# An encoder layer on eight cores: own buffers for the first weight chunks and tokens, another first eviction, and gate weights behind the first reloads

## The chip, the cores and the metric

The kernel is one program that runs on all 8 cores of one Trainium2 chip, each core on its own 10,240 of the 81,920 tokens; the cores exchange nothing. A core has five engines with a program each: TensorE (PE, matrix products into PSUM), VectorE (DVE), ScalarE (ACT), GpSimd (POOL) and SyncE (SP). SP, ACT and POOL also issue DMAs. The metric is device time in microseconds (us) of the slowest of the eight cores.

## The reference

An encoder layer is applied to ten sequences of 8192 tokens with 1024 features. Cut to what matters here:

```python
ada = jnp.einsum('bd,de->be', jax.nn.silu(c), w_ada) + b_ada        # (.., 3072)
shift, scale, gate = jnp.split(ada[:, None, :], 3, axis=-1)
h = rms_norm(x, g_pre) * (1 + scale) + shift
proj = jnp.einsum('bsd,de->bse', h, w_in)
qa, ka, va, za, qb, kb, vb, zb, ga, gb = jnp.split(proj, cuts, axis=-1)
oa = neighbourhood_attention(qa, ka, va, na_rpb) * jax.nn.silu(za)
ob = sliding_window_attention(qb, kb, vb, sw_sink) * jax.nn.silu(zb)
merged = (jax.nn.sigmoid(ga) * (oa @ w_pa) + jax.nn.sigmoid(gb) * (ob @ w_pb))
y = jnp.einsum('bsd,de->bse', merged, w_out)
return x + gate * rms_norm(y, g_post)
```

(The reshapes to heads are left out.) Scale and shift are needed before the first projection; the gate only when the first output rows are finished.

## The kernel before

A core owns 20 blocks of 512 tokens and keeps everything of a block in SBUF. `work_order` writes one list of items for all engines by hand; each engine walks the list in order and does its share of each item. The names: `X` loads an x tile of 128 tokens, `NS` and `NC` are the two ACT steps of its norm (square with sum, scaled copy to `xn`), `T` turns a quarter of a block with TensorE and evicts it, scaled and shifted, to `hT`; `KA VA QA KB VB QB` are projections, `Z` and `G` the gates' projections, `P` and `Y` the output products, `qk` and `pv` the attention steps. `("gate", 0, 0)` and `("gate", 0, 1)` multiply the third part of `w_ada`, which gives the output gate of all sequences; DVE finishes it in `gp8`, SP stores it to `ggd` in DRAM and loads it, broadcast, as `GG`.

**The start.** The first two parts of `w_ada` come as eight chunks of 128 x 2048 into three buffers `wst` that lie in `hT`; SP waits for TensorE before it reuses one. TensorE multiplies each chunk with `siluT` (L619), turns block 0 behind chunk 3 (L535), and after a few small steps (L629, DVE L943 to L953) the scales `mod` are ready. Of blocks 0 and 1, DVE evicts the odd quarters (L985) and ACT the even ones (L759). x tiles go through two buffers `xs`.

**Weights.** All weights lie in DRAM in 32 bits and are used in 16. `DIRECT` units (KA, VA, KVB, QA, QB, ZA, ZB) are loaded and cast by POOL (L1078) into one of four slots of `wbuf`, used for blocks 0 and 1, and written back by SP (L1149) as 16-bit copies. The H units (gates' and output products' weights) and OUT units are cast from DRAM to DRAM by POOL (`casts`, L1140). From then on SP reloads units from the 16-bit copies (L1156), each when the unit four places before it in `wbuf` has been used:

```python
e.wait_ge(s_fill, C.unit_end[units[j - NW]])
if j - NW < n_direct:
    e.wait_ge(d_cv[units[j - NW][0]], 16)
if k <= 2:
    e.wait_ge(d_cv[nm], 16)
e.dma_start(out=wbuf[:, j % NW, 0:8 * U_W[nm]], in_=w_bf[nm])
```

Between the write-backs and the first reload SP issues the gate weights `gst` (L1175), eight tiles of 128 x 1024 in buffers that are idle at that time (`xr`, `t1`, `GG`, `m12`, `mT`). SP's DMAs are served in the order of issue from one queue, ACT's and POOL's from queues of their own, all by the same 16 DMA engines.

## Time and profile before

| what | us |
|---|---|
| median of the runs | 2672.95 |
| lowest and highest of the 3 runs | 2663.5, 3041.84 |
| the profiled execution | 2662.01 |
| its span (slowest core, core 0) | 2660.5 |
| spans of the other seven cores | 2632.1 to 2653.3 |
| TensorE busy in the span | 2520.3 (95%) |
| VectorE busy | 1466.8 (55%) |
| ScalarE busy | 1341.9 (50%) |

The span runs from the first to the last instruction of a core; the profiled execution's own time lies 1.5 us above it. The granted clock is the TensorE clock that the chip allowed, as a share of 2.4 GHz: 0.981 to 0.985 in the mean on every core, with 0.5 (1.2 GHz) where TensorE had been idle. A wait is told by the engine that waited and by what ended the wait.

### The profile page before, as it was taken

The numbers are of one execution on the slowest core, as the hardware profiler recorded it, in microseconds if no ns is written. First come the engines' busy times: TensorE is split into PE (matmuls) and PEld (weight loads), VectorE is DVE, ScalarE is ACT, GpSimd is POOL, SyncE is SP. The second block draws the span as 40 slices with busy tenths as digits, with TensorE's granted clock in tenths as the row PEclk, the third lists the DMA queues.
The fourth block names the chain that finished last, engine by engine and source line by source line (L and its number), as shares of the span: only waits on it lengthen the run. The fifth ranks groups of instructions, "written<-read, shape, count | busy, mean of one in ns | idle before, by whom it ended". The sixth has DMA issues, their size and how long they took to land.

```text
span 2660.5 us, 57768 instructions; the slowest of 8 cores (2632.1 to 2660.5 us)
## 1 busy us (share of the span) xinstructions
PE 2520.3 (95%) x18764; PEld 1349.7 (51%) x19080; DVE 1466.8 (55%) x2799; ACT 1341.9 (50%) x2180; POOL 445.1 (17%) x672
## 2 busy tenths in 40 slices
PE   5766999999999999999999999999999999999997
PEld 1332455564555554555645555545556446556443
DVE  1452454666655556665555566655456665554773
ACT  3351555555555555555555555555555555555442
POOL 0010212111121212121211112121212121111122
PEclk8887999999999999999999999999999999999999
DMA  9798645455554636364555555463636455544444
GB/s 259 170 215 130 204 147 197 155 187 169 173 184 159 211 138 217 138 217 153 197 167 175 171 179 182 160 207 135 230 126 217 152 190 173 179 171 162 160 166 143
DMA packets 90669, 469.70 MB, mean 177 GB/s; under 512 B 10936, under 2 KB 10936, under 8 KB 67792
## 3 DMA queue, kind: packets, MB, share of 16 engines
q1 hardware_dynamic: 53760, 322.84, 36.3%
q0 software_dynamic: 24528, 99.10, 13.6%
q10 hardware_dynamic: 12096, 44.05, 4.8%
q8 instruction: 168, 2.75, 0.4%
q14 instruction: 117, 0.96, 0.1%
HBM read 432.36 MB, written 57.18 MB: 184 GB/s over the span
## 4 chain that ended last, share of the span: by engine, by line
PE 85%; DMA 5%; issue 3%; DVE 3%; ACT 2%; another core or an unknown queue 1%; POOL 0%; SPq 0%; DVEq 0%; ACTq 0%; POOLq 0%
PE MM L519 28%; PE MM L524 13%; PE MM L680 11%; PE MM L690 8%; PE MM L509 6%; PE MM L502 6%; PE S L565 3%; PE OB L600 3%; PE S L572 2%; PE OB L611 2%; DMA wbuf<-bf_QA 1%; ACT PT L806 1%; PE MM L535 1%; PE MM L545 1%; DMA xs<-xe 1%
## 5 line engine op out<-in xcount | busy, mean ns | idle before, releaser
L519 PE MATMUL MM<-hT,wbuf 128*128 128x512 bf16 x3447 | 826.6, 381 | 22.8 <-DMA wbuf<-bf_QA 8.6
L806 ACT ACTIVATE PT<-S 128x1024 bf16<-128x1024 f32 (+1 forms) x560 | 539.3, 963 | 311.1 <-PE S L572 185.8
L784 ACT ACTIVATE th<-MM 128x512 f32<-128x512 f32 x480 | 288.9, 602 | 484.6 <-PE MM L519 340.0
L519 PEld LDWEIGHTS MM<-hT,wbuf 128*128 128x128 bf16 x3584 | 323.6, 98 | 381.6 <-issue 54.9
L524 PE MATMUL MM<-hT,wbuf 128*128 128x256 bf16 x3072 | 367.4, 273 | 1.8 <-ACT hT L759 1.8
L524 PEld LDWEIGHTS MM<-hT,wbuf 128*128 128x128 bf16 x3072 | 288.3, 98 | 53.7 <-issue 18.9
L1117 POOL TENSOR_TENSOR mT<-m 128x512 bf16<-128x512 f32 x160 | 203.4, 1271 | 637.5 <-DVE m L1017 570.0
L680 PE MATMUL MM<-oT,wbuf 128*128 128x512 bf16 x1203 | 296.7, 381 | 7.5 <-issue 3.0
L690 PE MATMUL MM<-wbuf,mT 128*128 128x512 bf16 x1222 | 295.9, 379 | 5.8 <-DVE t L1027 2.1
L843 DVE TENSOR_TENSOR PT<-PT,TS 128x1024 bf16<-128x1024 bf16 x230 | 166.0, 722 | 242.9 <-ACT PT L806 242.7
L1017 DVE SCALAR_TENSOR_TENSOR m<-th,MM 128x512 f32<-128x512 f32 x320 | 214.5, 685 | 105.5 <-PE MM L680 103.0
L867 DVE TENSOR_TENSOR PT<-PT,TN 128x768 bf16<-128x768 bf16 (+1 forms) x160 | 111.6, 698 | 222.1 <-ACT PT L806 221.2
L509 PE MATMUL MM<-hT,wbuf 128*128 128x512 bf16 x816 | 197.8, 386 | 31.2 <-ACT hT L759 16.3
L690 PEld LDWEIGHTS MM<-wbuf,mT 128*128 128x128 bf16 x1280 | 114.5, 98 | 133.9 <-issue 18.7
L794 ACT ACTIVATE ysq<-MM 128x512 bf16<-128x512 f32 x160 | 95.6, 597 | 166.4 <-PE MM L690 162.7
L680 PEld LDWEIGHTS MM<-oT,wbuf 128*128 128x128 bf16 x1280 | 112.2, 98 | 127.6 <-issue 19.8
L502 PE MATMUL MM<-wbuf,hT 128*128 128x512 bf16 x652 | 152.8, 383 | 15.7 <-DMA wbuf<-bf_VA 14.4
L1008 DVE SCALAR_TENSOR_TENSOR sz<-th,MM 128x512 bf16<-128x512 f32 x160 | 109.8, 686 | 94.8 <-ACT th L784 93.7
L600 PEld LDWEIGHTS OB<-VA,PT 128*128 128x128 bf16 x2560 | 123.3, 98 | 65.2 <-issue 12.7
L863 DVE SCALAR_TENSOR_TENSOR PT<-PT,small,TN 128x768 bf16<-128x768 bf16 (+1 forms) x80 | 96.2, 1203 | 94.2 <-ACT PT L806 94.2
L1126 POOL TENSOR_SCALAR small<-small 128x1 f32<-128x1 f32 x80 | 25.3, 316 | 729.4 <-ACT ysq L794 728.0
L1027 DVE TENSOR_TENSOR t<-MM,GG 128x512 f32<-128x512 f32 x160 | 110.2, 690 | 62.5 <-ACT ysq L794 56.2
(102 smaller groups left out, 2550.6 us busy)
## 6 DMA issues: line engine op xcount, KB each, us to landing
wbuf<-bf_H SPq DMA_DIRECT2D x160, 768.0 KB, 6.0
xs<-xe ACTq DMA_DIRECT2D x84, 512.0 KB, 7.1
xr<-xe POOLq DMA_DIRECT2D x80, 512.0 KB, 5.6
wbuf<-bf_OUT SPq DMA_DIRECT2D x40, 1024.0 KB, 5.8
y<-xr POOLq DMA_DIRECT2D x80, 512.0 KB, 4.0
wbuf<-bf_QA SPq DMA_DIRECT2D x19, 1024.0 KB, 6.8
wbuf<-bf_KA SPq DMA_DIRECT2D x19, 1024.0 KB, 6.0
wbuf<-bf_VA SPq DMA_DIRECT2D x19, 1024.0 KB, 6.0
```

The source lines that it names most:

```text
L502: m = e.matmul(bank[:, :], lhsT=lhs(kc), rhs=w[:, kc, :], start=(kc == 0), stop=(kc == 7))
L509: m = e.matmul(bank[:, :], lhsT=w[:, kc, c0:c0 + 128], rhs=hT[:, kc, o:o + 512], start=(kc == 0), stop=(kc == 7))
L519: m = e.matmul(bank[:, :], lhsT=w[:, kc, c0:c0 + 128], rhs=hT[:, kc, o:o + 512], start=(kc == 0), stop=(kc == 7))
L524: m = e.matmul(bank[:, a:a + 256], lhsT=w[:, kc, c0:c0 + 128], rhs=block_tokens(k, kc, a, a + 256), start=(kc == 0), stop=(kc == 7))
L600: m = e.matmul(OB[u % 2][:, j * 65:(j + 1) * 65], lhsT=pt[:, (j % 2) * 2 + j // 2, q:q + 128], rhs=VA[:, (k + g) % 2, b, 4 * x + j, :], st ...
L680: m = e.matmul(bank[:, :], lhsT=w[:, pi * 4 + c, 256:384], rhs=oT[:, k % 2, pi * 4 + c, :], start=(c == 0), stop=(c == 3))
L690: m = e.matmul(bank[:, :], lhsT=mT[:, kc, t * 128:(t + 1) * 128], rhs=w[:, kc, :], start=(kc == 0), stop=(kc == 7))
L784: e.activation(out=th[:, i % 2, :], in_=bank[:, :], func=AF.Tanh, scale=0.5).then_inc(s_th, 1)
L806: e.activation(out=pt, in_=sc, func=AF.Exp).then_inc(s_exp, 1)
L843: e.tensor_tensor(out=pt, in0=pt, in1=TS[:, y, :], op=ALU.mult).then_inc(s_p, 1)
L1017: e.scalar_tensor_tensor(out=m12[:, pi, :], in0=th[:, i % 2, :], scalar=1.0, in1=bank[:, :], op0=ALU.add, op1=ALU.mult).then_inc(s_m, 1)
L1117: e.tensor_tensor(out=mT[:, fc, :], in0=m12[:, 0, :], in1=m12[:, 1, :], op=ALU.add).then_inc(s_mT, 1)
```

## The change

It has four parts.

1. **Buffers.** Each of the eight chunks of `w_ada` has a buffer of its own (in `hT`, `mT`, `KA`, slot 3 of `wbuf`, `oT`), and so has each of the eight x tiles of blocks 0 and 1 (`xb`: `xs`, `xr`, `t1`, `GG`, `m12`). SP issues all chunks without a wait, with the table constants `cst` behind the second; ACT issues four x tiles at its start and four after chunk 3 is multiplied. Six small constant loads become one (`cin`, kept in `small`). The tables' sources (`cb`, `rp`) are loaded after the last chunk has been multiplied, since they lie where chunks were. POOL's load of KA waits for three chunks instead of four.
2. **Eviction.** `by_dve`: DVE evicts all four quarters of block 0, and the odd ones of block 1 as before. In the list, `T` of block 0 now stands ahead of the norms of block 1.
3. **Gate weights.** SP reloads QA, KA and VA first, and issues the gate weights behind them. The two gate items move from the end of the fills of k = 0 to the place behind `Z` of kind 0 of k = 1; with them moves the store to `ggd`, and `GG` is loaded ahead of OUT0 instead of H0. DVE waits for the store before the first `turn` of k = 1, POOL waits for the gates before it loads into `xr`.
4. **Casts.** With the gate items gone from there, the casts of H6 and H7 hang on `("KB", 2)` and those of OUT on `("QB", 1, 0)`.

```diff
-    order += norm_items(0) + [("tables", 12), ("tables", 13), ("tables", 14)] + norm_items(1)
-    order += four("T", 0) + four("KA", 0) + four("T", 1) + four("KA", 1)
+    order += norm_items(0) + [("tables", 12), ("tables", 13), ("tables", 14)] + four("T", 0) + norm_items(1)
+    order += four("KA", 0) + four("T", 1) + four("KA", 1)
...
         fills += four("QB", k) + z_items(k, 0)
+        if k == 1:
+            fills += [("gate", 0, 0), ("gate", 0, 1)]
...
-        fills += out_items(k - 1) if k > 0 else [("gate", 0, 0), ("gate", 0, 1)]
+        fills += out_items(k - 1) if k > 0 else []
...
+def by_dve(item):
+
+    return item[1] == 0 or item[1] == 1 and item[2] % 2 == 1
...
-        e.dma_start(out=xs[:, 0, :], in_=xe[0:128, :]).then_inc(d_x[0], 16)
-        e.dma_start(out=xs[:, 1, :], in_=xe[128:256, :]).then_inc(d_x[1], 16)
-        e.wait_ge(d_const, N_CONST)
+        for n in range(4):
+            e.dma_start(out=xb[n], in_=xe[n * 128:(n + 1) * 128, :]).then_inc(d_xb[n], 16)
+        e.wait_ge(d_const, 16)
...
-                if k == 1 and item[2] == 0:
-                    e.wait_ge(s_adamm, 5)
-                if n >= 2:
+                if n == 4:
+                    e.wait_ge(s_adamm, 4)
+                if 4 <= n < 8:
+                    e.dma_start(out=xb[n], in_=xe[n * 128:(n + 1) * 128, :]).then_inc(d_xb[n], 16)
+                if n >= 8:
...
+                if k == 1:
+                    e.wait_ge(d_ggd, 16)
...
-                 ("gate", 0, 0): ("H6", "H7"), ("gate", 0, 1): ("OUT0", "OUT1")}
+                 ("KB", 2): ("H6", "H7"), ("QB", 1, 0): ("OUT0", "OUT1")}
...
-                    e.wait_ge(s_adamm, 4)
+                    e.wait_ge(s_adamm, 3)
                     load_direct(0)
...
+        e.dma_start(out=small[:, SM_IN:SM_END], in_=cin).then_inc(d_const, 16)
         for kc in range(8):
-            if kc >= 3:
-                e.wait_ge(s_adamm, kc - 2)
-            e.dma_start(out=wst[:, kc % 3, :], in_=wada_r[:, kc, 0:2048]).then_inc(d_wst[kc % 3], 16)
+            e.dma_start(out=wst[kc], in_=wada_r[:, kc, 0:2048]).then_inc(d_wst[kc], 16)
+            if kc == 1:
+                e.dma_start(out=ca[:, 0:N_CA], in_=cst[:, 0:N_CA]).then_inc(d_cst, 16)
+        e.wait_ge(s_adamm, 11)
...
         for j in range(n_direct):
             load_unit(j)
+        for j in range(n_direct, n_direct + 3):
+            load_unit(j)
         e.wait_ge(s_tab, tab_end)
...
+        e.wait_ge(s_xn, 8)
         for kc in range(8):
             e.dma_start(out=gst[kc], in_=wada_r[:, kc, 2048:3072]).then_inc(d_gst, 16)
-        for j in range(n_direct, len(units)):
+        for j in range(n_direct + 3, len(units)):
             nm, k = units[j]
-            if nm == "H0" and k % 4 == 0:
+            if nm == "H3" and k == 0:
+                e.wait_ge(s_ggrow, 3)
+                e.dma_start(out=ggd, in_=gp8[:, 0, :]).then_inc(d_ggd, 16)
+            if nm == "OUT0" and k % 4 == 0:
```

How this moves instructions is seen at four places. In the rows, an engine's instructions stand in their order, with the line of the kernel's file and the shape.

SP, from the last write-backs to the reload of KVB, before (`bf_` are the 16-bit copies; the `w_ada` rows are the gate weights):

```order
L1149 DMA bf_ZA<-wbuf 128x4096
L1149 DMA bf_ZB<-wbuf 128x4096
L1172 DMA oT<-b_gate 8x1024
L1173 DMA oT<-g_post 8x1024
L1175 DMA xr<-w_ada 128x1024 x3
L1175 DMA t<-w_ada 128x1024
L1175 DMA GG<-w_ada 128x1024
L1175 DMA m<-w_ada 128x1024
L1175 DMA mT<-w_ada 128x1024 x2
L1156 DMA wbuf<-bf_QA 128x4096
L1156 DMA wbuf<-bf_KA 128x4096
L1156 DMA wbuf<-bf_VA 128x4096
```

and now:

```order
L1164 DMA bf_ZB<-wbuf 128x4096
L1171 DMA wbuf<-bf_QA 128x4096
L1171 DMA wbuf<-bf_KA 128x4096
L1171 DMA wbuf<-bf_VA 128x4096
L1187 DMA oT<-b_gate 8x1024
L1188 DMA oT<-g_post 8x1024
L1191 DMA xr<-w_ada 128x1024 x3
L1191 DMA t<-w_ada 128x1024
L1191 DMA GG<-w_ada 128x1024
L1191 DMA m<-w_ada 128x1024
L1191 DMA mT<-w_ada 128x1024 x2
L1171 DMA wbuf<-bf_KVB 128x2048
```

The eight gate weight tiles moved from ahead of three reloads to behind them, directly ahead of KVB's.

ACT, from the norms of block 1 to the second four casts of KA, before (`xn<-xs` are norm steps, `hT<-MM` the evictions of turned tokens):

```order
L741 ACTIVATE xn,small<-xs 128x1024
L747 ACTIVATE xn<-xs,small 128x1024
L759 ACTIVATE hT<-MM,mod 128x512 x4
L773 CAST KA<-MM 128x512 x4
L759 ACTIVATE hT<-MM,mod 128x512 x4
L773 CAST KA<-MM 128x512 x4
```

and now:

```order
L738 DMA m<-xe 128x1024
L751 ACTIVATE xn,small<-xr 128x1024
L757 ACTIVATE xn<-xr,small 128x1024
L751 ACTIVATE xn,small<-t 128x1024
L757 ACTIVATE xn<-t,small 128x1024
L751 ACTIVATE xn,small<-GG 128x1024
L757 ACTIVATE xn<-GG,small 128x1024
L751 ACTIVATE xn,small<-m 128x1024
L757 ACTIVATE xn<-m,small 128x1024
L784 CAST KA<-MM 128x512 x4
L770 ACTIVATE hT<-MM,mod 128x512 x4
L784 CAST KA<-MM 128x512 x4
```

The four evictions of block 0 behind the norms are gone from ACT; in DVE's list `hT<-MM,mod 128x512` stands twelve times in a row instead of eight.

POOL, at the casts, before (`bf_H<-w_H` and `bf_OUT<-w_OUT` are the casts, the others small steps of norms of blocks 2 and 3):

```order
L1103 TENSOR_TENSOR small<-small 128x1
L1140 DMA bf_H<-w_H 32x12288 x8
L1140 DMA bf_OUT<-w_OUT 32x16384 x2
L1100 TENSOR_SCALAR small<-small 128x1
L1103 TENSOR_TENSOR small<-small 128x1
```

and now:

```order
L1116 TENSOR_TENSOR small<-small 128x1
L1155 DMA bf_H<-w_H 32x12288 x8
L1113 TENSOR_SCALAR small<-small 128x1
L1116 TENSOR_TENSOR small<-small 128x1
L1155 DMA bf_OUT<-w_OUT 32x16384 x2
```

The two OUT casts moved behind the first norm of block 3; the eight H casts stay together behind the last norm of block 2.

TensorE, from the end of the k = 0 steps to the first projections of k = 1, now (`MM<-hT,wbuf 128x512 x8` on L514 is KB, `MM<-wbuf,hT 128x128 x32` is VB, L524 is QB and Z, L570 and L577 are scores):

```order
L507 MATMUL MM<-wbuf,hT 128x512 x8
L570 MATMUL S<-QA,KA 128x192 x4
L514 MATMUL MM<-hT,wbuf 128x512 x8
L616 MATMUL OB<-VB,PT 128x65 x8
L668 MATMUL MM<-wbuf,hT 128x128 x32
L570 MATMUL S<-QA,KA 128x192 x4
L524 MATMUL MM<-hT,wbuf 128x512 x8
```

and before:

```order
L642 MATMUL MM<-m,siluT 8x512
L642 MATMUL MM<-mT,siluT 8x512 x2
L565 MATMUL S<-QA,KA 128x192 x4
L509 MATMUL MM<-hT,wbuf 128x512 x8
L611 MATMUL OB<-VB,PT 128x65 x8
L663 MATMUL MM<-wbuf,hT 128x128 x32
L565 MATMUL S<-QA,KA 128x192 x4
L519 MATMUL MM<-hT,wbuf 128x512 x8
```

The gate products (L642, sixteen in two groups) no longer stand ahead of KB; they come behind four QB and four Z projections of k = 1.

## Rows read from the trace of the kernel before

**Rows 1.** Waits of TensorE, 0 to 300 us: line, releaser: us, times, longest.

```profile
PE S L619 <- DMA hT<-w_ada: 25.7, 4, 15.3
PE MM L509 <- ACT hT L759: 16.3, 2, 14.1
PE MM L502 <- DMA wbuf<-bf_VA: 14.4, 1, 14.4
PE MM L509 <- DMA wbuf<-bf_KA: 13.7, 1, 13.7
PE MM L519 <- DMA wbuf<-bf_QA: 8.6, 1, 8.6
```

**Rows 2.** TensorE from 300 us on: stretch, busy (count), granted clock, DMA share, GB/s.

```profile
300.00:2660.00 2360.00, 2311.78 (x17539) 1.00 0.52 175
```

**Rows 3.** TensorE in time: start, us, line, what, count, [idle before <-releaser].

```profile
15.27 3.44 PE L619 MATMUL S<-hT,siluT 128*8 128x512 f32 x4 [15.27 <-DMA hT<-w_ada]
...
20.25 1.88 PE L619 MATMUL S<-hT,siluT 128*8 128x512 f32 x4
...
53.76 3.57 PE L619 MATMUL S<-hT,siluT 128*8 128x512 f32 x4 [9.09 <-DMA hT<-w_ada]
...
80.52 8.23 PE L509 MATMUL MM<-hT,wbuf 128*128 128x512 bf16 x31 [14.07 <-ACT hT L759]
88.58 1.95 PE L535 MATMUL MM<-idb,xn 128*128 128x128 bf16 x32
```

**Rows 4.** First evictions of turned tokens, DVE and ACT in time.

```profile
67.76 1.90 DVE L985 TENSOR_SCALAR hT<-MM,mod 128x512 bf16<-128x512 bf16 x4 [0.18 <-DVE mod L953]
...
76.91 2.77 ACT L759 ACTIVATE hT<-MM,mod 128x512 bf16<-128x512 bf16 x4
```

**Rows 5.** Stretch 10 to 30 us (last: clock, DMA share, GB/s); ACT's fifth norm.

```profile
10.00:30.00 20.00, 14.11 (x29) 2.71 (x30) 1.24 (x8) 11.54 (x21) 2.98 (x8) 1.00 0.93 306
...
53.87 1.06 ACT L741 ACTIVATE xn<-xs 128x1024 bf16<-128x1024 f32 x1 [20.01 <-DMA xs<-xe]
```

**Rows 6.** SP's queue in time: gate weights, reloads of QA and VA.

```profile
137.21 2.44 SPq L1175 DMA_DIRECT2D xr<-w_ada  x3
...
144.57 0.69 SPq L1156 DMA_DIRECT2D wbuf<-bf_QA  x1
...
150.97 0.32 SPq L1156 DMA_DIRECT2D wbuf<-bf_VA  x1
```

**Rows 7.** DMA queues, 160:250, then 137:158: packets, MB, share (q1 SP, q0 POOL).

```profile
q0 software_dynamic: 469, 8.39, 79.9%
q1 hardware_dynamic: 601, 3.78, 16.9%
...
q1 hardware_dynamic: 1183, 4.75, 77.1%
```

**Rows 8.** Casts: durations, first and last start; landing; issue row (median to landing).

```profile
L1140 POOL DMA_DIRECT2D bf_H<-w_H x8: 493/501/578, 158.2 to 161.7; - x8
L1140 POOL DMA_DIRECT2D bf_OUT<-w_OUT x2: 501/501/501, 162.1 to 162.6; - x2
...
DMA to landing us min/median/max: 14.0/50.6/88.9
...
bf_H<-w_H POOLq DMA_DIRECT2D x8, 768.0 KB, 43.2
```

**Rows 9.** TensorE in time: first gate, next step, KB of block 2, H1.

```profile
247.64 2.74 PE L642 MATMUL MM<-xr,siluT 128*8 128x512 f32 x6
...
254.61 0.42 PE L611 MATMUL OB<-VB,PT 128*128 128x65 bf16 x8
...
264.83 1.67 PE L509 MATMUL MM<-hT,wbuf 128*128 128x512 bf16 x7 [0.16 <-issue]
...
291.32 1.89 PE L519 MATMUL MM<-hT,wbuf 128*128 128x512 bf16 x7
```

**Rows 10.** Core 2, TensorE in time at its reload of QB.

```profile
245.46 3.57 PE L519 MATMUL MM<-hT,wbuf 128*128 128x512 bf16 x8 [14.88 <-DMA wbuf<-bf_QB]
```

More of the change, by code:

```diff
@@ L70, in norm_items @@
 def norm_items(j):
-    out = [("X", j, 0), ("X", j, 1)]
+    out = [("X", j, t) for t in range(4)]
     for t in range(4):
         out += [("NS", j, t), ("NC", j, t)]
-        if t + 2 < 4:
-            out.append(("X", j, t + 2))
     return out
@@ L248, in __init__ @@
             if what == "T":
-                n_hT += (0 if item[1] < 2 and item[2] % 2 else 2) * len(halves(item[1], n_tb))
-                self.hT[item] = n_hT
+                if by_dve(item):
+                    n_hTd += 2
+                    self.hT[item] = n_hTd
+                else:
+                    n_hT += 2 * len(halves(item[1], n_tb))
+                    self.hT[item] = n_hT
             if what == "Z":
@@ L391, in build @@
     d_const, d_cst, d_rp = sem("d_const"), sem("d_cst"), sem("d_rp")
-    d_wst = [sem("d_wst%d" % s) for s in range(3)]
+    d_wst = [sem("d_wst%d" % s) for s in range(8)]
+    d_xb = [sem("d_xb%d" % n) for n in range(8)]
     d_x = [sem("d_x0"), sem("d_x1")]
@@ L483, in bank_of @@
             if n >= NMM:
-                before = C.filled[n - NMM]
-                if before[0] == "T" and before[1] < 2 and before[2] % 2:
-                    e.wait_ge(s_hTd, 4 * before[1] + before[2] + 1)
-                else:
-                    e.wait_ge(*emptied(before))
+                e.wait_ge(*emptied(C.filled[n - NMM]))
             return MM[n % NMM]
@@ L653, in pe_prog @@
             elif what in ("QA", "QB"):
-                if what == "QA" and item[2] == 0:
+                if what == "QA" and item[2] == 0 and k > 0:
                     e.wait_ge(s_hT, C.hT["T", k + 1, 3])
@@ L750, in act_prog @@
                 q = item[2]
-                if k == 0 and q == 0:
+                if by_dve(item):
+                    continue
+                if k == 1 and q == 0:
                     e.wait_ge(s_mod, 2)
-                if k >= 2 or q % 2 == 0:
-                    bank = filled(item)[:, :].bitcast(BF16)
+                bank = filled(item)[:, :].bitcast(BF16)
                 o = (k % 3) * 512
-                for kc2 in range(0 if k < 2 and q % 2 == 1 else 2):
+                for kc2 in range(2):
                     kc = 2 * q + kc2
```

79 lines of the change are left out of this document (37 added, 42 removed).

## The prediction

> **What bounds the kernel now.** I read the waits of TensorE first [rows 1], then the stretches [rows 2]. After 300 us TensorE is busy for 2311.78 of 2360 us at full granted clock, and its waits there name no DMA. So nearly all that an order of loads can give lies in the first 265 us. There TensorE waits 25.7 us for w_ada, 16.3 us for the turned and modulated tokens hT of the first blocks (the last step that ACT and DVE make before projections can start), and 8.6, 13.7 and 14.4 us for the reloads of QA, KA and VA. The reader is to see two knots.
>
> The first knot [rows 3 to 5]: the last chunk of w_ada is multiplied only at 53.76 us, because its buffer came free late and its load ran beside the casts of KA and VA. The scales are ready at 67.6. Then ACT, which works in order, evicts its half of block 0 only at 76.91, behind the norms of block 1, whose x tiles came late. The first projection, KA(0), starts at 80.52.
>
> The second knot [rows 6 to 8]: SP issues the eight gate weight loads from 137.21 and the reload of QA behind them at 144.57. GpSimd issues all ten casts of H and OUT weights between 158.2 and 162.6. While they run, from 160 to 250 us, queue 0 moves 469 packets and SP's queue 601: about one for one, 6.7 per us for SP. Between 137 and 158 us SP's queue moved 1183 in 21 us, 56 per us. A 1 MB reload of 128 rows and, as I count them, 16 small completion packets passes in 144 / 56 = 3 us without casts and in 144 / 6.7 = 21 us with them. The casts are a wall for whatever stands in SP's queue.
>
> **First stage.** I call D the time by which TensorE comes earlier to the turning of block 1 (88.58 us before) [rows 3]; everything up to the casts shifts with it, because GpSimd issues them after the four norms of block 2.
> Lower bound: the w_ada and x loads come no earlier than now. DVE then evicts all of block 0 behind the scales: it takes 1.90 us for four instructions, so 3.8 for eight, from 67.76 to 71.6 [rows 4]. KA(0) takes 88.58 - 80.52 = 8.1 us and ends at 79.7. The norms of block 1 are done at 76.9, before ACT's own eviction. D = 88.6 - 79.7 = 9. The four instructions more on DVE cost 1.9 us here, and take away ACT's 2.77 us and its place behind the norms.
> Upper bound: all chunks are issued by about 12 us, an estimate from the eight gate loads, which SP issued in 7.4 us. The first chunk takes TensorE 20.25 - 15.27 = 5.0 us, of which 3.44 - 1.88 = 1.6 are its start at the lower clock level, 1.2 GHz, out of idleness; the others take 3.43 each [rows 3]. The constants for DVE now come behind two chunks in the same queue; at 306 GB/s [rows 5] the 2.1 MB of chunks, 0.5 MB of constants and as much x beside them take 13 to 15 us, so TensorE starts near 19.5 instead of 15.27. Eight chunks and the transposes then end at 19.5 + 27.5 + 1.6 + 1.9 = 50.5, the scales are ready 5.5 to 7.5 us later, and with 3.8 us of eviction KA(0) starts at 60 to 62: D near 20.
> Between: the x tiles of block 1 are issued near 35 us, four at once. Now two are issued once five chunks are multiplied, by the same count near 37, and ACT idles for 20.01 us until the first lands at 53.87, some 17 us later; they share the DMA engines with the casts of KA and VA, which stay where they are (KA's waits for one chunk less) [rows 5]. The fourth would land near 68, its norm takes 3.4 us, and TensorE turns block 1 at 72 to 73: D = 16. The last chunk of w_ada shares the engines with the cast of KA as well and may come after 47 us, when TensorE wants it; a stall of 5 us there and 1.2 GHz behind it take up to 10 us from D's upper bound. I take D = 13, between 9 and 16.
>
> The DMA engines are already 0.93 busy from 10 to 30 us, at 306 GB/s [rows 5], so buffers alone move little. The Trainium skill, "DMA: Bandwidth & Descriptors", section "Issuing engines are not separate DMA queues", says that loads issued by several engines run on the same 16 DMA engines and interleave, and save only issue time; taken strictly it speaks against this part of the change, and the sum by it would stand at the lower bound, D = 9 and 2643 us.
>
> **Reloads before gate weights.** QA and KA are issued as soon as the write-back of ZB is out, near 124 us, and VA when ZA's work ends (150.97 now, 138 then) [rows 6]. At 56 packets per us each lands in 3 to 6 us, before the casts at 158.2 - D = 145. The waits of 8.6, 13.7 and 14.4 us go, and with each the start at 1.2 GHz behind it: eight projections take 3.57 us behind a wait and 1.89 in the run [rows 9, 10], 1.7 us more. TensorE could then be at the reload of KB/VB for block 2 at 250.9 - 36.7 - 5.1 - D. Here 250.9 is 264.83 less the two gates of 6.97 us each that stood ahead and now come later [rows 9]. With D = 13 that is 196.
>
> **What is late next.** The gate weights take the place of the reloads in front of the wall. They are issued only from about 151.3 - D to 158.7 - D, eight times 144 packets = 1152. Until the casts bite, some 4 us after their first issue (162 - D), about 9 us at 56 per us less VA's 144 let 360 pass, so 790 are left. KVB of block 2 and QB of block 1 stand behind them in the same queue. The casts of H alone, 8 of 768 KB against 2 of 1024 KB for OUT, are 75% of the bytes [rows 8]. Ten casts last from 158.2 to 162.6 + 88.9 = 251.5; three quarters are 70 us, while the first landing (14.0) and the median of the eight (43.2) give steps of 8.8 us and 74 for the eighth. I take 72. In the last 68 us of them SP's queue moves 6.7 per us, 456 packets; 334 gate packets and KVB's 144 remain, 9 us at 56 per us. KVB lands at 158.2 - D + 81 = 226. The casts of OUT can't be ahead of it: GpSimd issues them behind the first norm of block 3, which ACT reaches only after the score step behind KB and VB. QB follows KVB in 2.5 us, less than the 4 us of work in between.
> So TensorE waits some 30 us there, once instead of three times, and starts at 1.2 GHz (1.7 us). Gain = 250.9 - 1.7 - (158.2 - D + 81) = 10.0 + D = 23 us.
> Bounds: for the casts 62 us (seven steps of 8.8) to 93 us (all ten, as now) in place of 72, for D 9 to 20: gain from 19 - 21 = -2 us to 30 + 10 = 40 us. Less than nothing needs both worst ends at once. I keep the middle, since both readings of the casts lie within 2 us of it.
>
> **Edits at nothing.** One load of constants for six: all are awaited at once and hidden by w_ada, which starts 3 us sooner in SP's queue; if that counts, it is inside D. The gates move behind Z of block 1: the same 13.9 us of TensorE, at another place; their weights landed ahead of KVB in the queue. The wait of DVE for the stored gate row before the first turns of k = 1 blocks the weighing of scores behind it, but lies at least 10 score steps behind the gates; without that cover it costs one store, some 3 us. The final gate row is loaded before OUT0 instead of H0: once in four blocks, at work where TensorE had no DMA wait [rows 2].
>
> **The sum.** The profiled run took 2662.0 us (span 2660.5). 2662.0 - 23.0 = 2639.0. The runs shown have 2663.5 as the lowest and 2672.95 as the median, of three with one far out; the profile agrees with the lowest, and I forecast against it. About 2% is what a measurement of this kernel can tell from no change.
>
> **Rivals.**
> 1. No wall: gate weights and KVB pass in time and TensorE meets no wait of note. Gain 36.7 + 5.1 + D = 51 to 62, 2600 to 2611 us. For it: some of the gate weights do pass before the casts. Against it: core 2, which came sooner to this place, still waited 14.88 us for QB, until 245.46, about when the casts end [rows 10], and packets go one for one [rows 7]. I give 0.12. The Trainium skill, "DMA: Bandwidth & Descriptors", section "Queues, rings and completion order", says that an engine changes queues at packet boundaries and drains about 9 to 17 descriptors of one queue before it changes. If a turn moved that many rows of a reload, KVB would pass in 2 to 3 us beside the casts and this rival would hold. The rows above show 3.78 MB in 601 packets, some 6 KB each: one row a turn.
> 2. The start gives nothing: the x tiles or the last chunk are starved by the casts of KA and VA more than I think, D = 0 to 5. Gain 10 to 15, 2647 to 2652 us. For it the 0.93 share; against it what DVE's eviction alone gives. Chance 0.20.
> 3. Slower: the OUT casts become a second wall. They start, as I estimate from the work between, some 9 us behind the start of KB and last a quarter of 93, 23 us. H1 is issued right behind VB and passes at 6.7 per us or when they end. TensorE needs H1 only 291.3 - 264.8 + 13.9 = 40 us behind KB [rows 9], so Z and the gates cover them with 8 us to spare. From a start 17 us behind KB on they show, and at the worst a wait is all of them, 23 us, with 2.6 for the reload and 1.7 at 1.2 GHz: 2639 + 27 = 2666 us. Chance 0.08.
> My forecast, one wait of 20 to 40 us at KVB, has 0.60.
>
> **How the numbers follow.** The forecast's own range is 2622 to 2656 (gain 40 to 6). Rival 2 lies in it, rivals 1 and 3 at its ends. From 2606 to 2668 about 0.2 is left out: half of rival 1, part of rival 3, and what no case holds. Faster by over 2% needs 53 us, below 2609: most of rival 1 with D above 11, 0.10. Slower by over 2% needs a fault that no row shows: 0.02. Within 2%: 0.88.
>
> **What would show it.** KA(0) at 62 to 71 us. No wait for QA, KA or VA; a wait of about 30 us for wbuf<-bf_KVB ending near 226 us, or one for QB soon after. The H casts issued near 145 and the OUT casts near 235. No wait for xr<-w_ada at the gates. From the start of KB to the end 2660.5 - 264.8 + 13.9 = 2410 us, gates included. I am wrong if gate weights are through before the casts start, if D is under 5, or if a wait stands at an H reload.

## The result and the profile after

The changed kernel runs at 2635.63 us in the median (2632.76 to 2636.11, 5 runs) against 2659.23 for the kernel before (2652.91 to 2672.95, 4 runs); the ratio is 0.9917, with a 95% interval from 0.989 to 0.9944. Medians, differences and ratios from here on leave out the slow runs, in which the cores of one half of the chip show a lower granted clock and the time is longer (here 2695.0, and before 2927.9 and 3041.84). The forecast was 2639. The profiled execution took 2636.11 us, 25.9 less than the profiled one of before, where 23.0 were forecast.

The cores of the changed kernel lie together; before they lay 28 us apart.

```profile
core 0: 2631.9 us, clock 0.988
...
core 2: 2624.9 us, clock 0.990
...
core 7: 2634.6 us, clock 0.987
```

TensorE's waits in the first 300 us, on the slowest core, 7 (line, releaser: us, times, longest), to be laid beside [rows 1]:

```profile
PE MM L514 <- DMA wbuf<-bf_KVB: 27.8, 1, 27.8
PE S L624 <- DVE small L984: 23.2, 1, 23.2
PE MM L514 <- DVE hT L996: 5.4, 1, 5.4
...
PE MM L514 <- ACT hT L770: 1.9, 1, 1.9
```

QA, KA and VA are gone, KVB stands alone, and the waits for w_ada inside the chunks are gone too: TensorE waits once, for its start. The same engine in time (start, us, line, what, count, idle before it and what ended it), beside [rows 3, 9]:

```profile
23.25 3.21 PE L624 MATMUL S<-hT,small 128*8 128x512 f32 x4 [23.25 <-DVE small L984]
...
55.13 5.55 PE L634 MATMUL OB<-oabN,TN 8*128 8x8 f32 x32 [0.93 <-DVE TN L954]
66.06 9.16 PE L514 MATMUL MM<-hT,wbuf 128*128 128x512 bf16 x32 [5.38 <-DVE hT L996]
75.06 1.95 PE L540 MATMUL MM<-idb,xn 128*128 128x128 bf16 x32
...
221.55 3.57 PE L514 MATMUL MM<-hT,wbuf 128*128 128x512 bf16 x8 [27.82 <-DMA wbuf<-bf_KVB]
...
244.90 2.74 PE L647 MATMUL MM<-xr,small 128*8 128x512 f32 x6
```

The turning of block 1 stands at 75.06 instead of 88.58: D, the time by which TensorE comes earlier to it, is 13.5. From KB at 221.55 to the end of the span are 2413 us. The H casts (durations, first and last start; landing) answer to [rows 8], the queues from 150 to 210 us (packets, MB, share) to [rows 7]:

```profile
L1155 POOL DMA_DIRECT2D bf_H<-w_H x8: 491/500/584, 142.0 to 145.5; - x8
...
DMA to landing us min/median/max: 4.5/34.0/66.7
```

```profile
q0 software_dynamic: 355, 5.90, 85.2%
q1 hardware_dynamic: 359, 1.30, 10.5%
```

One packet of SP's queue passes for one of the casts, 6.0 per us; 5.90 MB in 355 packets are 16.6 KB each, against 3.6 KB in SP's. From the last H cast's landing on (145.5 + 66.7 = 212.2) SP's queue has the engines to itself:

```profile
q1 hardware_dynamic: 797, 3.38, 101.8%
```

That row is of 212 to 222 us. Ahead of the casts, from 135.8 to 146 us, it had not run at this pace: ACT's queue with its x tiles (q10) ran beside it.

```profile
q1 hardware_dynamic: 291, 1.68, 66.9%
q10 hardware_dynamic: 237, 0.88, 28.5%
```

KVB's reload, issued at 156.84, took 64.5 us, as the last row of this group says, until 221.3 (issues: KB each, median us to landing), and the gate weights ahead of it up to 76.2:

```profile
mT<-w_ada SPq DMA_DIRECT2D x2, 512.0 KB, 76.2
wbuf<-bf_QB SPq DMA_DIRECT2D x1, 1024.0 KB, 55.5
...
wbuf<-bf_KVB SPq DMA_DIRECT2D x1, 512.0 KB, 64.5
```

### The profile page after: what moved, and what is told of

Its sections match the earlier page's. It is cut to its first block, busy times and chain, and to the rows that moved or that the text cites. A ratio compares the mean times of both kernels' runs of the same rounds, so it can differ in the third digit from the quotient of the medians.

```text
span 2634.6 us, 58077 instructions; the slowest of 8 cores (2624.9 to 2634.6 us)
## 1 busy us (share of the span) xinstructions
PE 2538.6 (96%) x19080; PEld 1349.5 (51%) x19080; DVE 1468.9 (56%) x2803; ACT 1341.1 (51%) x2176; POOL 440.4 (17%) x672
## 3 DMA queue, kind: packets, MB, share of 16 engines
q0 software_dynamic: 24528, 99.10, 13.9%
## 4 chain that ended last, share of the span: by engine, by line
PE 92%; DMA 2%; issue 1%; ACT 1%; DVE 1%; another core or an unknown queue 1%; POOL 0%; DVEq 0%; SPq 0%; ACTq 0%; POOLq 0%
PE MM L524 29%; PE MM L529 13%; PE MM L685 11%; PE MM L695 9%; PE MM L514 7%; PE MM L507 6%; PE S L570 3%; PE OB L605 3%; PE S L577 3%; PE OB L616 2%; PE MM L540 1%; PE MM L550 1%; PE MM L668 1%; DMA xr<-xe 1%
## 5 line engine op out<-in xcount | busy, mean ns | idle before, releaser
L524 PE MATMUL MM<-hT,wbuf 128*128 128x512 bf16 x3584 | 847.9, 380 | 2.3 <-ACT hT L770 1.8
L524 PEld LDWEIGHTS MM<-hT,wbuf 128*128 128x128 bf16 x3584 | 323.1, 98 | 371.9 <-issue 44.4
L685 PE MATMUL MM<-oT,wbuf 128*128 128x512 bf16 x1280 | 311.1, 381 | 1.0 <-DVE oT L1065 1.0
L695 PE MATMUL MM<-wbuf,mT 128*128 128x512 bf16 x1280 | 302.1, 380 | 0.8 <-POOL mT L1130 0.8
L514 PE MATMUL MM<-hT,wbuf 128*128 128x512 bf16 x840 | 201.8, 385 | 35.1 <-DMA wbuf<-bf_KVB 27.8
```

The lines of the kernel that those rows point to most:

```text
L514: m = e.matmul(bank[:, :], lhsT=w[:, kc, c0:c0 + 128], rhs=hT[:, kc, o:o + 512], start=(kc == 0), stop=(kc == 7))
L524: m = e.matmul(bank[:, :], lhsT=w[:, kc, c0:c0 + 128], rhs=hT[:, kc, o:o + 512], start=(kc == 0), stop=(kc == 7))
L685: m = e.matmul(bank[:, :], lhsT=w[:, pi * 4 + c, 256:384], rhs=oT[:, k % 2, pi * 4 + c, :], start=(c == 0), stop=(c == 3))
L695: m = e.matmul(bank[:, :], lhsT=mT[:, kc, t * 128:(t + 1) * 128], rhs=w[:, kc, :], start=(kc == 0), stop=(kc == 7))
```

## The experiments

Twelve kernels were run. Four take the change apart, two move what stands at the casts, five cut the casts into shorter rows, and one moves the constants. Each was timed in five rounds beside the kernel before. The latter's own times scatter from 2645 to 2679 us, and so the ratios' intervals are wide; the runs of a kernel with the changed order agree within 6 us. These kernels are compared with each other by their medians too, though those come from different chips.

### Eviction alone

The kernel before with `by_dve` and `four("T", 0)` ahead of the norms of block 1, nothing else.

```diff
-    order += norm_items(0) + [("tables", 12), ("tables", 13), ("tables", 14)] + norm_items(1)
-    order += four("T", 0) + four("KA", 0) + four("T", 1) + four("KA", 1)
+    order += norm_items(0) + [("tables", 12), ("tables", 13), ("tables", 14)] + four("T", 0) + norm_items(1)
+    order += four("KA", 0) + four("T", 1) + four("KA", 1)
```

> The kernel before with one part of the change: VectorE evicts all of block 0's turned tokens, and they stand ahead of the norms of block 1; the three w_ada buffers, the x buffers and the order of reloads stay as before. Theory A (the two parts of the change add up, each by its own mechanism): KA(0) starts at 71 to 72 us instead of 80.5, the turning of block 1 moves from 88.6 to about 80 (bound by the last norm of block 1 at 77), D = 9, and since the casts are issued by the work, everything behind moves with it: 9 us at the end, ratio to before 0.9966. The waits for QA, KA, VA stay at 8.6, 13.7, 14.4 within 3 us. Rival B (a reload's landing in the first 250 us is set by the DMA engines and not by the work): TensorE comes 9 us earlier to QA, KA and VA and waits those 9 us there, ratio 0.999 to 1.001.

Measured: ratio 1.0022 (0.9983 to 1.006), median 2662.6. The start did what was expected, turning of block 1 at 75.5 to 82.1 us on the eight cores. But the gain was eaten, and more on some cores than was won: the mean of the eight spans is 2648.9 us, and 2642.8 in the kernel before. Waits of core 1 (span 2672.5), then of core 7 (span 2622.3), from 90 to 300 us:

```profile
PE MM L524 <- DMA wbuf<-bf_QA: 46.4, 1, 46.4
PE MM L514 <- DMA wbuf<-bf_KA: 18.2, 1, 18.2
```

```profile
PE MM L524 <- DMA wbuf<-bf_QB: 16.1, 1, 16.1
PE MM L507 <- DMA wbuf<-bf_VA: 5.0, 1, 5.0
```

On core 1 the reload of QA and the first and last H cast were issued at

```profile
135.04 0.56 SPq L1162 DMA_DIRECT2D wbuf<-bf_QA  x1
...
L1146 POOL DMA_DIRECT2D bf_H<-w_H x8: 493/498/578, 146.6 to 150.0; - x8
```

and on core 7 at

```profile
126.16 0.43 SPq L1162 DMA_DIRECT2D wbuf<-bf_QA  x1
...
L1146 POOL DMA_DIRECT2D bf_H<-w_H x8: 493/498/578, 143.3 to 146.7; - x8
```

With 17.1 us between them QA lands 20.3 us after its issue, as the casts begin; with 11.6 it takes 74.3 us. The other six cores lie between, in nearly the same order:

| from QA's issue to the first H cast, us | 11.6 | 11.7 | 12.8 | 13.9 | 14.0 | 14.4 | 15.4 | 17.1 |
|---|---|---|---|---|---|---|---|---|
| from QA's issue to its landing, us | 74.3 | 64.7 | 58.5 | 39.5 | 36.3 | 48.1 | 27.9 | 20.3 |

So it is a steep slope: 5.5 us between the reload and the casts go with 54 us of landing time and 50 us of difference in a core's span, and the metric takes the worst of eight. Rival B has the end right: the work brought the casts forward, and the queue did not bring the reload forward as much.

### Order alone

The kernel before with the reloads of QA, KA and VA ahead of the gate weights, and the gates' place and the casts' items that go with it (parts 3 and 4).

```diff
         for j in range(n_direct):
             load_unit(j)
+        for j in range(n_direct, n_direct + 3):
+            load_unit(j)
         e.wait_ge(s_tab, tab_end)
```

> The kernel before with the other part alone: reloads of QA, KA, VA ahead of the gate weights, gates behind Z of block 1, casts of H6, H7 and OUT behind KB and QB of that block; the start is that of before. Theory A: no wait for QA, KA, VA (36.7 us and 5.1 at 1.2 GHz go), one wait of 26 to 31 us for KVB of block 2 in their place, which ends about 81 us behind the first H cast (near 237 us); gain 10 to 13 us, ratio 0.995 to 0.996. Rival B (the order is worth more, and the start was what gave the KVB wait, because the casts came 13 us earlier): KVB wait under 15 us, gain 25 or more. Rival C: the order gives nothing alone, the wait at KVB is as long as the three were (over 36 us), ratio 0.998 to 1.002.

Measured: median 2646.87, ratio 0.9971 (0.9943 to 1.0). Every one of the eight cores has one wait for KVB, of 20.0 to 26.8 us, and none for QA, KA or VA; the cores' spans lie within 12 us. Theory A holds in kind; the gain, 4.3 us between the medians of that chip (2651.16 before) and some 8 by the ratio, is less than the 10 to 13 expected. Most of it comes from evening out: in the profiled executions the longest span falls from 2660.5 to 2647.5 us, their mean only from 2642.8 to 2641.6. From here to the changed kernel, which adds D = 13.5 us at the start, are 2646.9 - 2635.6 = 11.3 us.

### Order undone

The changed kernel with the gate weights first again.

```diff
-        for j in range(n_direct, n_direct + 3):
-            load_unit(j)
         e.wait_ge(s_tab, tab_end)
...
-        for j in range(n_direct + 3, len(units)):
+        for j in range(n_direct, len(units)):
```

> The changed kernel with its SP queue put back: gate weights first, reloads of QA, KA and VA behind them; gates on TensorE, casts, buffers and eviction stay as changed. Theory A: start as changed (turning of block 1 at 75 us), waits of 8 to 15 us each for QA, KA and VA come back (35 to 40 in all, 5 more at 1.2 GHz), the 28 us wait for KVB goes or is under 5; 8 to 13 us slower than the changed kernel, ratio to before 0.995 to 0.997. Rival C (order worth nothing): within 2 us of the changed kernel.

Measured: median 2651.34, ratio 0.9994 (0.9964 to 1.0024), 15.7 us slower than the changed kernel where 8 to 13 were expected. The waits came back unevenly; here those of core 1, the slowest:

```profile
PE MM L524 <- DMA wbuf<-bf_QA: 38.7, 1, 38.7
...
PE MM L514 <- DMA wbuf<-bf_KA: 5.3, 1, 5.3
```

Its start was as good as the changed kernel's (turning of block 1 at 74.47) and is lost entirely: without the order, D is worth nothing, as with the eviction alone. So the two parts don't add. The order is worth 15.7 us with the quick start, and the quick start is worth 11.3 us only with the order.

### Eviction undone

The changed kernel with the first evictions shared by ScalarE and VectorE again, and with `T` of block 0 behind the norms of block 1 again.

```diff
-    return item[1] == 0 or item[1] == 1 and item[2] % 2 == 1
+    return item[1] < 2 and item[2] % 2 == 1
```

> The changed kernel with the eviction put back: ScalarE evicts half of block 0's turned tokens and does so behind the norms of block 1; buffers and order stay as changed. Theory A (buffers of their own for the x tiles carry the start, and the eviction is then worth little): the last norm of block 1 ends at 62 to 63 us, ScalarE's four evictions 3 us later, KA(0) starts at 65 to 67 instead of 66.1, the time is within 2 us of the changed kernel. Rival B (the eviction carries the start, the buffers little): KA(0) starts at 70 to 75, 5 to 9 us slower than the changed kernel.

Measured: median 2634.78, ratio 0.9916 (0.9887 to 0.9946): the changed kernel's. ScalarE in time on core 7 shows why so little hangs on it:

```profile
61.97 1.06 ACT L751 ACTIVATE xn<-m 128x1024 bf16<-128x1024 f32 x1 [2.21 <-DMA m<-xe]
...
64.25 1.15 ACT L757 ACTIVATE xn<-m,small 128x1024 bf16<-128x1024 f32 x1 [1.14 <-POOL small L1116]
65.31 2.77 ACT L770 ACTIVATE hT<-MM,mod 128x512 bf16<-128x512 bf16 x4
```

With the x tiles of block 1 in buffers of their own, ScalarE is through with the norms at 65.3, where it stood at 76.9 before [rows 4]. KA(0) started at 68.44 here and at 63.6 to 68.4 over the cores, against 64.6 to 66.4. In the mean over the eight cores the turning of block 1 stands at 88.0 us before, at 79.6 with the eviction alone, at 75.0 here with the buffers (the whole of part 1) and no eviction, and at 74.5 with both: 8.4, 13.0 and 13.5 us.

The buffers made no room on the DMA engines. From 0 to 60 us these moved 14.99 MB before and 15.47 MB in the changed kernel, and from 10 to 60 us they were busy for 0.98 and 1.00 of the time. The Trainium skill, "DMA: Bandwidth & Descriptors", section "Issuing engines are not separate DMA queues", has loads of several engines share the same 16 DMA engines and save only issue time; the trace agrees with the sharing. What does not follow from it is that D stays at the eviction's 8.4: what changed is which loads come first. Chunks and tiles are issued earlier, and part 1 also takes the tables' sources out of their way. In the kernel before, SP issued these 2848 KB (800 KB of constants and the four `rpbx` loads) from 37.38 us on, beside the x tiles of block 1 (first row); in the changed kernel it does so from 54.28 on, behind the last chunk (second row):

```profile
37.93 2.38 SPq L1168 DMA_DIRECT2D oT<-rpbx  x4
...
54.66 2.64 SPq L1181 DMA_DIRECT2D oT<-rpbx  x4
```

How much of the 13.0 us is due to the buffers themselves and how much to this, no run separates.

### Gate weights behind QB

```diff
-        for j in range(n_direct, n_direct + 3):
+        for j in range(n_direct, n_direct + 5):
             load_unit(j)
```

> The changed kernel with the eight gate weight loads moved again, behind the reloads of KVB and QB in SP's queue; casts as they are. Theory A (packets of SP's queue pass at 6.7 per us while the casts run, to about 210 us): KVB, issued at 157, lands near 178 and QB near 200, so no wait at KVB and at most 3 us at QB; the gate weights have 875 of 1152 packets left at the end of the casts and land near 226, and ZA's reload, behind them, near 229, where TensorE wants it at about 208: a wait of 15 to 22 us for ZA takes the place of the 28 us for KVB, 5 to 12 us faster than the changed kernel. Rival B (the gate weights have no part in it; KVB waits for the casts themselves to end): the KVB wait stays at 20 to 28 us and the time within 2 us of the changed kernel.

Measured: median 2649.16, ratio 0.9958 (0.9923 to 0.9992), 13.5 us slower than the changed kernel, where 5 to 12 us faster were expected. Core 5, 90 to 300 us:

```profile
PE MM L524 <- DMA wbuf<-bf_ZA: 26.6, 1, 26.6
PE MM L524 <- DMA wbuf<-bf_QB: 15.2, 1, 15.2
```

KVB has no wait, so it isn't the casts as such that hold it (rival B falls). But SP's queue moved only 149 packets from 150 to 190 us on core 0 (238 in the changed kernel), as it got nothing new until 158.6: the loads that could have used its turns early were held back. As packets pass one for one in the casts, a turn not used is lost.

### Casts dealt out

```diff
-        casts = {("QA", 1, 0): ("H0", "H1"), ("KA", 2, 0): ("H2", "H3"), ("VA", 2, 0): ("H4", "H5"),
-                 ("KB", 2): ("H6", "H7"), ("QB", 1, 0): ("OUT0", "OUT1")}
+        casts = {("QA", 1, 0): ("H0", "H1"), ("KB", 2): ("H2", "H3"), ("QB", 1, 2): ("H4", "H5"),
+                 ("gate", 0, 0): ("H6", "H7"), ("G", 0, 0, 0): ("OUT0", "OUT1")}
...
+            if item in casts and item[0] != "QA":
+                e.wait_ge(s_fill, C.fill[item] + 1)
```

> The changed kernel with the casts dealt out: H0 and H1 as now, H2 and H3 only when TensorE has done KB of block 2, H4 and H5 behind QB's third group, H6 and H7 behind the first gate, OUT behind the first G. Theory A (the eight H casts issued together are the wall, and the gate weights ahead of KVB in the queue of reloads make KVB's landing late): with two casts the wall ends near 160 us, KVB, issued at 157, lands by 170 to 175, TensorE starts KB near 194 us without a wait, no later reload shows over 5 us: 24 to 29 us faster than the changed kernel, ratio to before near 0.982. Rival B (the late landing comes from what is queued, gate weights and reloads of 1 MB, and not from the casts): the KVB wait stays over 15 us. Rival C (the casts are only moved under the reloads of QB, ZA and H, which then wait): no wait at KVB, but 10 to 25 us of waits at QB, ZA or H reloads, gain 5 to 15 us.

Measured: median 2637.35, ratio 0.9907 (0.9871 to 0.9942), no faster than the changed kernel. Rival C comes nearest, with longer waits and without the 5 to 15 us that it had to gain. KVB landed 15.4 us after its issue on core 7, and TensorE met its wait later:

```profile
259.05 3.57 PE L524 MATMUL MM<-hT,wbuf 128*128 128x512 bf16 x8 [15.80 <-DMA wbuf<-bf_H]
278.25 3.57 PE L524 MATMUL MM<-hT,wbuf 128*128 128x512 bf16 x8 [11.12 <-DMA wbuf<-bf_H]
```

The same casts, later, now lie over the reloads of H, which took up to 48.6 us, and no longer over KVB's: 26.9 us of waits for 27.8. The wall moves with the casts, and moving them in this way is no cure.

### Casts in quarters: H alone, then all

The casts of before are flat: a whole unit of 128 x 3072 values is contiguous, and goes as 32 rows of 12,288. Cut by columns, the DMAs have 128 rows of 768.

```diff
             for nm in casts.get(item, ()):
-                e.dma_start(out=w_bf[nm], in_=w_unit[nm]).then_inc(d_cv[nm], 16)
+                w = 8 * U_W[nm] // 4
+                for c in range(0, 8 * U_W[nm], w):
+                    e.dma_start(out=w_bf[nm][:, c:c + w], in_=w_unit[nm][:, c:c + w]).then_inc(d_cv[nm], 16)
```

For H alone OUT stays whole. SP waits for four times the count where it waits for such a cast.

> The changed kernel with each H cast issued as four DMAs of a quarter of the columns, so that a row of the cast is a quarter as long; same bytes, same place. Theory A (the DMA engines alternate between the queues row by row, so that the share of SP's queue is set by the length of the rows of the casts): SP's queue moves 20 to 27 packets per us in the casts instead of 6.7, gate weights and KVB pass by 175 to 190 us, no wait or under 5 us at KVB, 23 to 29 us faster than the changed kernel, though the casts end later. Rival B (the share goes by bytes or by queue, not by rows): SP's queue moves 6 to 8 packets per us as before and the KVB wait stays at 25 to 30 us. Rival C (casts in short rows take so much longer that the wall becomes longer than it becomes lower): a wait of over 10 us at KVB or at a reload of H.

Measured, H alone: median 2623.3, ratio 0.9852 (0.9803 to 0.99), 12.3 us faster than the changed kernel, about half of what theory A had. Rival B falls: SP's queue moved 1162 packets from 150 to 190 us on core 0, 29 per us. The KVB wait is gone and, as rival C had it, one for a later H reload has come, the fourth, on core 7:

```profile
262.29 3.57 PE L524 MATMUL MM<-hT,wbuf 128*128 128x512 bf16 x8 [14.37 <-DMA wbuf<-bf_H]
```

Its reload was issued at 232.13, and the OUT casts, still flat, at 201.8 and 202.4. Two causes were open: these casts, or SP's order.

> The changed kernel with all ten casts, those of OUT too, each issued as four DMAs of a quarter of the columns. With only H so cut (the run before) SP's queue moved 1162 packets from 150 to 190 us instead of 238, the KVB wait was gone and one wait of 14.3 us for the fourth H reload, issued at 230.5 and landed near 260 beside the OUT casts in their long packets, stood in its place. Theory A (the length of the cast's packets sets the share of SP's queue, for OUT as for H): that reload passes in 6 to 12 us, no DMA wait over 3 us is left between 90 and 300 us, 24 to 30 us faster than the changed kernel, ratio to before 0.979 to 0.982. Rival B (that wait came from SP's own order, the reload stands behind the store of the gate row that TensorE's gates release, and the casts have no part in it): a wait of 10 to 15 us stays there and the time is that of the run with H alone cut, within 2 us.

Measured, all ten: median 2608.87, ratio 0.9795 (0.9746 to 0.9844), 26.8 us faster than the changed kernel. It is the best of all kernels here; whether it is faster than the kernel before by more than 2% is open, since the interval reaches 0.9844. The only DMA wait of its slowest core, 5, from 90 to 300 us is

```profile
PE MM L524 <- DMA wbuf<-bf_H: 2.2, 1, 2.2
```

The fourth H reload took 17.7 us on that core, more than the 6 to 12 expected. SP's order is the same as with H alone, so the wait there was the flat OUT casts'. The account closes: 27.8 and the 1.7 us at 1.2 GHz go, 2.2 come, 27.3.

### Casts in halves

```diff
-                w = 8 * U_W[nm] // 4
+                w = 8 * U_W[nm] // 2
```

> The same with halves instead of quarters: each of the ten casts as two DMAs of half the columns. Theory A (share by packet length): SP's queue moves more than 6 and less than 29 packets per us between 150 and 190 us, near 15 to 20 (600 to 800 packets), the casts end sooner than with quarters; gate weights and KVB are about 450 packets behind the start of the casts and need 23 to 30 us, so KVB lands by 175 to 190 us, before TensorE wants it at 193: same time as with quarters within 4 us. Rival B (it is the flat, contiguous form of the whole cast that matters, not the length of its rows): SP's queue moves as many packets as with quarters, 1000 to 1300.

Measured: median 2613.18, ratio 0.9812 (0.9756 to 0.9868), 4.3 us slower than with quarters, with up to 5.3 us of waits for H reloads on a core. I counted packets from 150 to 190 us and had expected 600 to 800; core 0 moved 1053. That window was badly chosen: with quarters SP's queue moved no more in it (1113), as it ran out of loads. From 150 to 170 us all three forms still have loads waiting. Core 0 of the changed kernel, of halves, of quarters:

```profile
q0 software_dynamic: 111, 1.94, 82.5%
q1 hardware_dynamic: 108, 0.39, 9.6%
```

```profile
q0 software_dynamic: 507, 1.38, 55.9%
q1 hardware_dynamic: 506, 1.85, 39.9%
```

```profile
q1 hardware_dynamic: 771, 2.81, 52.6%
q0 software_dynamic: 782, 1.06, 42.3%
```

One for one each time (111 to 108, 507 to 506, 782 to 771), with cast packets of 17.5, 2.7 and 1.4 KB. SP's queue gets 5.4, 25.3 and 38.6 packets per us, and KVB lands 63.1, 34.5 and 21.8 us after its issue on that core. Length decides it, not the flat form alone: rival B of the halves falls by the landings, though the packet count as I had stated it would have left it standing.

### The kernel before, with quarters

The quartering of all ten casts in the kernel before, and then there with the eviction.

> The kernel before, with all ten casts cut into quarters and nothing of the change. Theory A (the casts in long packets are what made the reloads of QA, KA and VA late in the kernel before, and what gave a quicker start back to them when VectorE's eviction was tried alone): the waits of 8.6, 13.7 and 14.4 us for QA, KA and VA go or are under 5 us in all, nothing takes their place, 30 to 42 us faster than before, ratio 0.984 to 0.988, about as fast as the changed kernel or faster. Rival B (they are late because the gate weights stand ahead of them, 4 MB that have to pass first whatever the casts do): 10 us or more of these waits stay on most cores, gain under 25 us.

Measured: median 2633.7, ratio 0.9891 (0.9826 to 0.9957), 23.4 us faster than the kernel before beside it (2657.14), not the 30 to 42 expected. This one edit is worth as much as the whole change. No core waits for QA, KA or VA; something did take their place, on every core one wait for an H reload, of 7.9 to 11.7 us. Core 0:

```profile
PE MM L519 <- DMA wbuf<-bf_H: 11.5, 1, 11.5
```

On core 2 the first H reload was issued at 234.56, behind the store of the gate row (225.54) and its broadcast load (234.08), which waits for the store. The changed kernel has moved that load to OUT0. That this order makes the wait is read from the times of issue; no run tests it.

> The kernel before with VectorE's eviction of block 0 and with all ten casts cut into quarters. In long packets this eviction brought the turning of block 1 from 88.6 to about 79.5 us and nothing at the end (ratio 1.0022, interval 0.9983 to 1.006): QA's reload then waited 17 to 46 us on half of the cores. Theory A (the casts in long packets took the 9 us away): with the casts cut, turning of block 1 at 79 to 82 us, waits for QA, KA and VA under 10 us in all, and the 9 us arrive at the end: 2622 to 2628 us against 2634 of the kernel before with cut casts alone, ratio to before 0.984 to 0.987. Rival B (the 9 us are lost for another reason, because the write-backs and the gate weights set when QA's reload lands whatever the casts do): waits of 8 us or more for QA and the time within 3 us of 2634.

Measured: median 2625.82, ratio 0.991 (0.9865 to 0.9955). Core 1:

```profile
PE MM L524 <- DMA wbuf<-bf_H: 12.2, 1, 12.2
```

No wait for QA, KA or VA on any core, turning of block 1 at 77.2 to 79.9, and 7.9 us less than without the eviction. The ratios do not show this (0.991 and 0.9891), since the kernel before ran at 2652.03 beside this kernel and at 2657.14 beside the other. The profiled executions do: over the eight cores the turning of block 1 comes 10.5 us earlier in the mean (78.6 for 89.1) and the spans are 9.4 us shorter (2615.6 for 2625.0). In long packets the same eviction gave nothing (1.0022). So the casts in long packets took it.

### Constants first

```diff
         e.dma_start(out=small[:, SM_IN:SM_END], in_=cin).then_inc(d_const, 16)
+        e.dma_start(out=ca[:, 0:N_CA], in_=cst[:, 0:N_CA]).then_inc(d_cst, 16)
         for kc in range(8):
             e.dma_start(out=wst[kc], in_=wada_r[:, kc, 0:2048]).then_inc(d_wst[kc], 16)
-            if kc == 1:
-                e.dma_start(out=ca[:, 0:N_CA], in_=cst[:, 0:N_CA]).then_inc(d_cst, 16)
```

> The changed kernel with the load of the constants ahead of the first w_ada chunk in SP's queue instead of behind the second. Theory A (TensorE's start at 23.25 us is set by the landing of the constants, and nothing in the first stage but TensorE and the scales is late): the start moves to 15 to 19 us, all eight chunks run without a stall, KA(0) starts 4 to 8 us earlier (58 to 62), the casts and KVB's landing move as much: 4 to 7 us faster than the changed kernel. Rival B (the chunks are then late themselves, since the same bytes must come at 300 GB/s): a stall for w_ada of 3 us or more appears inside the eight chunks and KA(0) moves by under 2 us.

Measured: median 2637.1, ratio 0.99 (0.9859 to 0.994): no gain. TensorE started at 15.58 on core 4, the slowest, and stalled for the late chunks:

```profile
15.58 3.56 PE L624 MATMUL S<-hT,small 128*8 128x512 f32 x4 [15.58 <-DMA hT<-w_ada]
...
43.76 3.57 PE L624 MATMUL S<-oT,small 128*8 128x512 f32 x4 [3.59 <-DMA oT<-w_ada]
...
55.24 3.57 PE L624 MATMUL S<-oT,small 128*8 128x512 f32 x4 [4.94 <-DMA oT<-w_ada]
```

Rival B has the stalls, of 2.0 to 6.4 us on the eight cores, but they cost more than it had: KA(0) starts at 61.1 to 73.3 us, at 68.1 in the mean, against 65.6 in the changed kernel. The stretch to 55 us is bound by the DMA engines (the last three numbers: TensorE's clock, the DMA engines' share, GB/s):

```profile
10.00:55.00 45.00, 31.12 (x88) 6.98 (x88) 4.92 (x11) 15.12 (x37) 4.25 (x10) 0.90 1.00 281
```

A start before the chunks can follow buys stalls, and on core 4 both restarts are at 1.2 GHz (3.57 us for four products that take 1.88 in the run).

## Why the prediction was right, and where its sizes were off

**One long wait in place of three** was the step that carried the forecast, and it held: 27.8 us at KVB against some 30, ending at 221.55 against 226, no wait for QA, KA or VA, none for the gate weights, none at an H reload. The gates stand where they were put and from KB to the end are 2413 us (2410).

**The sum** was D + 10.0 = 23.0 and came to 25.9. KVB landed at 221.3 us instead of 226.2, and behind KB 1.8 us were given back (2413 less the 1.7 at 1.2 GHz, against 2410). The landing has three terms. The casts began 16.2 us earlier than before, not 13: 0.5 us of this is D (13.5 instead of 13), the other 2.7 that the casts moved by more than D. They lasted 212.2 - 142.0 = 70 us (72 taken). Behind them KVB took 9.1 us, for which I had 9, but by two errors that cancelled. Ahead of the casts SP's queue moved 29 packets per us (291 from 135.8 to 146), not the 56 that a stretch of [rows 7] had shown; of VA, the gate weights and KVB, 1440 packets by my count, 291 passed then and 581 from 146 to 212.2, so that 568 were left and not 478. Behind the casts it moved 80 per us (797 in 10 us), packets of QB among them, and again not 56. For the same reason the reloads of QA, KA and VA took 10.8, 14.7 and 9.5 us, not 3 to 6; TensorE came late enough not to wait.

That 2639 came so near is in part luck. The kernel before scatters by over 30 us from run to run, and it was the profiled execution that I forecast against; errors cancelled in the landing and, as follows, in the start.

**The start** came out inside its bounds by errors that cancelled. The constants landed late and TensorE began at 23.25, not near 19.5; the chunks then ran from there without any stall, where I had allowed 5 us for one; ScalarE took up the last x tile of block 1 at 62.61, not near 68. So the x tiles did not bind and TensorE, the scales and VectorE's eviction did: KA(0) at 66.06, in the 62 to 71 given. The constants-first run shows that the late start and the missing stall are one fact.

**The split of D** was mis-sized. I read the lower bound, 9 us, as what VectorE's eviction gives, and the buffers as an addition. It is the other way about: part 1 alone gives 13.0 of 13.5, the eviction alone 8.4, and undoing the eviction cost nothing. Nor were the sources of the tables, which part 1 moves behind the last chunk, in the prediction.

**That D reaches the end** I took for granted ("everything up to the casts shifts with it"). It is true in the new order and false in the old: alone, the eviction gained 8.4 us at the start and nothing at the end. Had the change been the start alone, that reasoning would have failed by all of D.

**Rival 1** (no wall) is excluded by the KVB wait on all eight cores, 25.0 to 28.2 us. The count of packets, one for one in three forms of the cast, speaks against its basis too. The Trainium skill, "DMA: Bandwidth & Descriptors", section "Queues, rings and completion order", has an engine go round between queues at packet boundaries, and turns of one for one (111 to 108) agree with that; it also has the engine drain some 9 to 17 descriptors of a queue before it changes. Taken as rows of a reload against one packet of a cast, as in that rival, this would have let KVB pass in a few microseconds; it took 64.5, and the trace doesn't agree. **Rival 2** (a start that gives nothing) fell with D = 13.5. **Rival 3** (a second wall at H1) did not come in the changed kernel; a wait of its kind did, at the fourth H reload, when the KVB wait was taken away and the OUT casts stayed flat, 14.37 us.

What I had seen and not followed up is the length of the cast's packets. The rows held it: 8.39 MB in 469 packets are 18 KB each [rows 7]. I used the rate that it sets as if it were given.

## What to carry to other kernels

Where two DMA queues compete and packets pass in turns, compare the bytes per packet of the two: a background copy in flat 16 KB packets slows every foreground load, and cutting it into rows of a few KB costs a line and was worth 27 us on the changed kernel and 23 on the kernel before, as much as all four parts of the change. A gain at the start of a kernel counts only when the next shared resource lets it through: look at what the gained time brings nearer (here the casts) and what it leaves where it was. With a metric of the slowest of eight cores, a wait that some cores have and others don't is a race that a few microseconds decide; an order that gives all of them the same wait may win by that alone, as the order (parts 3 and 4) did for the most part.

## What the hardware showed that I had not expected

- Packets of POOL's cast queue and SP's queue alternate one for one over 20 us to within 3% in three forms of the cast (111:108, 507:506, 782:771), whatever their sizes, 17.5 to 1.4 KB against 3.6.
- The H casts last longer when cut: in quarters at most 93 us from the first issue to the last landing on core 5 (145.5 to at most 161.3 + 76.9) against 70 flat. It cost little: the longest wait for an H reload on any core was 2.2 us.
- Once the casts were through, SP's queue moved 797 packets, 3.38 MB, in 10 us. Ahead of the casts, beside ACT's queue, it had moved 291 in 10.2 us.
- In the kernel before with the eviction, 5.5 us more between the issue of a 1 MB reload and the first cast went with 54 us less until its landing (17.1 to 20.3, 11.6 to 74.3).
